# Latent state space stage taken in steps of two heads with both directions, the diagonal decay blocks added before the product

### What is the reference?

```python
def ssd_scan(x, dt, bm, cm, s0, with_out, A):          # SSD_CHUNK = 128
    def step(s, inp):
        xc, dtc, bc, cc = inp
        cum = jnp.cumsum(dtc * A, axis=1)
...
        seg = jnp.where(tri, cum[:, :, None] - cum[:, None, :], -jnp.inf)
        cb = jnp.einsum('btgn,bsgn->btsg', cc, bc)
        w = jnp.exp(seg) * cb[..., None] * dtc[:, None]
        y = (jnp.einsum('btsgh,bsghp->btghp', w, xc)
             + jnp.exp(cum)[..., None] * jnp.einsum('btgn,bghpn->btghp', cc, s))
        return s_new, y
```

### What does the change do?

A step is now two heads with both directions. Both directions' exponentials of the long blocks go into one full 256 x 256 weight `W` per head: the forward one fills the row of source chunk 0, the backward one that of source chunk 1. Each direction's short (diagonal) block goes to a buffer `other`. VectorE adds `other` to the two diagonal blocks of `W`, and multiplies the whole by `cb`, which is now stored once, full. TensorE multiplies two full source rows per head instead of, for each direction, one full row and one half row. `read` has four buffers, `W` three for twice the content.

```diff
-    W, read = K.take(NW, 2, 3 * P), K.take(2, 2, LAT)
+    W, other, read = K.take(NW, 2, LT, LAT), K.take(NW, 2, LT, P), K.take(4, 2, LAT)
...
-            for i, (g, q, d) in enumerate(pairs):
-                if i + 1 < n_pairs:
-                    enter(i + 1)
-                else:
-                    pe.wait_ge(*scaled.at(i + 1))
-                if i + 2 < n_pairs:
-                    pe.wait_ge(*exped.at(i + 1))
-                    spread(i + 2)
...
-                for e in range(2):
-                    pe.matmul(outs[e], state[:, g, d, mine[e]], read[:, i % 2, e, :], start=(d == 0), stop=False)
-                pe.wait_ge(*weighted.at(i + 1))
...
-                for e in range(2):
-                    pe.matmul(outs[e], xt[:, g % 2, sa, mine[e]], w[:, e, 0:LAT], start=False, stop=False)
-                for e in range(2):
-                    mm = pe.matmul(outs[e][:, tb * P:tb * P + P], xt[:, g % 2, sb, mine[e]], w[:, e, LAT:LAT + P], start=False,
-                                   stop=(d == 1))
+            for n in range(n_both):
...
+                for d in range(2):
+                    i = 2 * n + d
+                    if i + 1 < n_pairs:
+                        enter(i + 1)
+                    else:
+                        pe.wait_ge(*scaled.at(i + 1))
+                    if i + 2 < n_pairs:
+                        pe.wait_ge(*exped.at(i + 1))
+                        spread(i + 2)
+                    for e in range(2):
+                        pe.matmul(outs[e], state[:, g, d, mine[e]], read[:, i % 4, e, :], start=(d == 0), stop=False)
+                pe.wait_ge(*weighted.at(n + 1))
...
+                for s in range(LT):
+                    for e in range(2):
+                        mm = pe.matmul(outs[e], xt[:, g % 2, s, mine[e]], W[:, n % NW, e, s, :], start=False, stop=(s == 1))
...
-                dve.tensor_tensor(w, w, mid(cb[:, g % 2, d, :], 2), ALU.mult).then_inc(*weighted.up())
+                both = W[:, n % NW, :, :, :].rearrange("p e s t -> p e (s t)")
+                diagonal = both.rearrange("p e (x t) -> p e x t", t=P)[:, :, 0:4:3, :]
+                link(dve.tensor_tensor(diagonal, diagonal, other[:, n % NW, :, :, :], ALU.add))
+                dve.tensor_tensor(both, both, mid(cb[:, g % 2, :], 2), ALU.mult).then_inc(*weighted.up())
...
-                for d in range(2):
-                    for b, (s, t, _diag) in enumerate(SSD_BLOCKS[d]):
-                        ins = dve.tensor_copy(cb[:, g % 2, d, b * P:b * P + P],
-                                              K.bank[:, SIDE, s * LAT + t * P:s * LAT + t * P + P])
+                dve.tensor_copy(cb[:, g % 2, :], K.bank[:, SIDE, :]).then_inc(*masked.up())
...
-            for i, (g, q, d) in enumerate(pairs):
-                weigh(i)
-                if i + 1 < n_pairs:
-                    scale(i + 1)
...
+            for n in range(n_both):
+                scale(2 * n + 1)
+                weigh(n)
+                if n + 1 < n_both:
+                    scale(2 * n + 2)
...
+                if n % 2 == 0 and n >= 2:
+                    add(n // 2 - 1)
...
-                    act.activation(w[:, 0:LAT], K.bank[:, LONG + i % 2, e * LAT:e * LAT + LAT], ACT.Exp,
+                    act.activation(W[:, i // 2 % NW, e, sa, :], K.bank[:, LONG + i % 2, e * LAT:e * LAT + LAT], ACT.Exp,
...
-                    ins = act.activation(w[:, LAT:LAT + P], K.bank[:, SHORT + i % 2, e * P:e * P + P], ACT.Exp,
+                    ins = act.activation(other[:, i // 2 % NW, e, sb, :], K.bank[:, SHORT + i % 2, e * P:e * P + P], ACT.Exp,
```

More of the change, by code:

```diff
@@ L2180, in ssd_latent @@
     nc = K.nc
-    NW, PAIRS = 3, 8
+    NW, HEADS = 3, 4
     LONG, SHORT, ENTER, OUT, SIDE = 0, 2, 4, 5, 7
     FAR = 1e30
-    xt, cb = K.take(2, LT, 512), K.take(2, 2, 3 * P)
-    W, read = K.take(NW, 2, 3 * P), K.take(2, 2, LAT)
+    xt, cb = K.take(2, LT, 512), K.take(2, LT * LAT)
+    W, other, read = K.take(NW, 2, LT, LAT), K.take(NW, 2, LT, P), K.take(4, 2, LAT)
     sq, pick = K.take(8, LAT), K.take(64, dtype=F32R)
@@ L2191, in ssd_latent @@
     pairs = [(g, q, d) for g in range(SG) for q in range(4) for d in range(2)]
-    n_pairs = len(pairs)
+    n_pairs, n_both = len(pairs), len(pairs) // 2
     with nc.Block() as block:
@@ L2253, in _ @@
             enter(0)
-            for i, (g, q, d) in enumerate(pairs):
-                if i + 1 < n_pairs:
-                    enter(i + 1)
-                else:
-                    pe.wait_ge(*scaled.at(i + 1))
-                if i + 2 < n_pairs:
-                    pe.wait_ge(*exped.at(i + 1))
-                    spread(i + 2)
-                c, at = 4 * g + q, i % PAIRS
-                if d == 0 and c % 2 == 0 and c >= 4:
+            for n in range(n_both):
+                g, q, c = n // HEADS, n % HEADS, n
+                if c % 2 == 0 and c >= 4:
@@ L2264, in _ @@
                     pe.wait_ge(*added.at(c - 2))
-                (sa, _ta, _da), _between, (sb, tb, _db) = SSD_BLOCKS[d]
-                w = W[:, i % NW, :, :]
                 outs = [K.bank[SP * e:SP * e + SP, OUT + c // 2 % 2, (c % 2) * LAT:(c % 2) * LAT + LAT] for e in range(2)]
                 mine = [slice((2 * q + e) * SP, (2 * q + e) * SP + SP) for e in range(2)]
-                for e in range(2):
-                    pe.matmul(outs[e], state[:, g, d, mine[e]], read[:, i % 2, e, :], start=(d == 0), stop=False)
@@ L2271, in _ @@
-                pe.wait_ge(*weighted.at(i + 1))
-                if at == 0:
-                    pe.wait_ge(*kept.at(2 * g + 2))
-                for e in range(2):
-                    pe.matmul(outs[e], xt[:, g % 2, sa, mine[e]], w[:, e, 0:LAT], start=False, stop=False)
-                for e in range(2):
-                    mm = pe.matmul(outs[e][:, tb * P:tb * P + P], xt[:, g % 2, sb, mine[e]], w[:, e, LAT:LAT + P], start=False,
-                                   stop=(d == 1))
+                for d in range(2):
[9 more added lines that the diff above has]
+                        pe.matmul(outs[e], state[:, g, d, mine[e]], read[:, i % 4, e, :], start=(d == 0), stop=False)
@@ L2279, in _ @@
+                pe.wait_ge(*weighted.at(n + 1))
+                if q == 0:
+                    pe.wait_ge(*kept.at(2 * g + 2))
+                for s in range(LT):
+                    for e in range(2):
+                        mm = pe.matmul(outs[e], xt[:, g % 2, s, mine[e]], W[:, n % NW, e, s, :], start=False, stop=(s == 1))
                 mm.then_inc(*used.up())
                 if g + 1 < SG:
-                    if at == 1:
+                    if q == 0:
                         score(g + 1)
-                    if at == 3:
+                    if q == 1:
@@ L2284, in _ @@
                         turn(g + 1, 0)
-                    if at == 5:
+                    if q == 2:
                         turn(g + 1, 1)
-                if at == 7 and g:
+                if q == 3 and g:
                     total(g - 1)
@@ L2293, in _, with weigh @@
             link = Link(dve, vector_step)
-            def weigh(i):
-                g, q, d = pairs[i]
-                dve.wait_ge(*exped.at(i + 1))
+            def weigh(n):
+                g = n // HEADS
+                dve.wait_ge(*exped.at(2 * n + 2))
                 dve.wait_ge(*masked.at(g + 1))
-                w = W[:, i % NW, :, :]
-                dve.tensor_tensor(w, w, mid(cb[:, g % 2, d, :], 2), ALU.mult).then_inc(*weighted.up())
+                both = W[:, n % NW, :, :, :].rearrange("p e s t -> p e (s t)")
+                diagonal = both.rearrange("p e (x t) -> p e x t", t=P)[:, :, 0:4:3, :]
+                link(dve.tensor_tensor(diagonal, diagonal, other[:, n % NW, :, :, :], ALU.add))
+                dve.tensor_tensor(both, both, mid(cb[:, g % 2, :], 2), ALU.mult).then_inc(*weighted.up())
             def scale(i):
@@ L2304, in scale @@
                 dve.wait_ge(*enters.at(i + 1))
-                if i >= 2:
-                    dve.wait_ge(*used.at(i - 1))
-                dve.tensor_tensor(read[:, i % 2, :, :], K.bank[:, ENTER, :].rearrange("p (e t) -> p e t", e=2),
+                if i >= 4:
+                    dve.wait_ge(*used.at(i // 2 - 1))
+                dve.tensor_tensor(read[:, i % 4, :, :], K.bank[:, ENTER, :].rearrange("p (e t) -> p e t", e=2),
                                   mid(ct[:, g, :], 2), ALU.mult).then_inc(*scaled.up())
@@ L2312, in mask @@
                 if g >= 2:
-                    dve.wait_ge(*weighted.at(PAIRS * (g - 1)))
-                for d in range(2):
-                    for b, (s, t, _diag) in enumerate(SSD_BLOCKS[d]):
-                        ins = dve.tensor_copy(cb[:, g % 2, d, b * P:b * P + P],
-                                              K.bank[:, SIDE, s * LAT + t * P:s * LAT + t * P + P])
-                ins.then_inc(*masked.up())
+                    dve.wait_ge(*weighted.at(HEADS * (g - 1)))
```

(32 more changed lines are left out.)

### What does the profiler show before the change?

One profiled execution on the slowest core, in us unless ns is written; L12 is line 12 of the kernel. 1 busy time (PEld: TensorE's weight loads), 2 busy tenths in 40 slices (PEclk: granted clock), 3 DMA queues, 4 the chain that ended last, 5 costly groups with the idle time before them and its releaser, 6 DMA issues. The chain is left out here.

```text
span 1865.6 us, 26426 instructions
## 1 busy us (share of the span) xinstructions
PE 1727.5 (93%) x10196; PEld 1470.9 (79%) x10196; DVE 1348.5 (72%) x2530; ACT 852.7 (46%) x1499; POOL 55.4 (3%) x113
## 2 busy tenths in 40 slices
PE   4899998668999999999898899999999899999997
PEld 3788876456788888877687776988888898999997
DVE  6777783457799999967996467669985545865594
ACT  2624334634554453226454455433344466665541
POOL 0900000000000000000000000000000000000000
PEclk9999998879999999999999999999999999999998
DMA  8343341013123224643564200535454554443452
GB/s 310 116 152 114 125 133 38 1 35 135 57 102 101 91 91 153 231 158 125 163 198 158 91 1 13 169 114 157 148 173 161 184 164 147 133 137 127 147 158 80
DMA packets 65462, 237.45 MB, mean 127 GB/s; under 512 B 7423, under 2 KB 8888, under 8 KB 65080
## 3 DMA queue, kind: packets, MB, share of 16 engines
q1 hardware_dynamic: 63416, 233.13, 38.0%
q10 hardware_dynamic: 1920, 2.63, 0.4%
HBM read 234.41 MB, written 1.05 MB: 126 GB/s over the span
## 5 line engine op out<-in xcount | busy, mean ns | idle before, releaser
L458 PE MATMUL banks<-m,weights_high 128*128 128x256 f32 (+1 forms) x4336 | 1048.6, 335 | 44.9 <-DVE weights_low L491 33.4
L458 PEld LDWEIGHTS banks<-m,weights_high 128*128 128x128 f32 x4336 | 740.6, 193 | 138.9 <-issue 29.3
L458 PE MATMUL banks<-m,weights_low 128*128 128x256 f32 (+1 forms) x2168 | 717.9, 331 | 0.0
L491 DVE TENSOR_TENSOR weights_low<-weight_ring,weights_high 128x1024 fp32r<-128x1024 f32 x293 | 355.9, 1223 | 236.6 <-ACT weights_high L486 235.7
L458 PEld LDWEIGHTS banks<-m,weights_low 128*128 128x128 f32 x2168 | 417.1, 192 | 37.5
L486 ACT ACTIVATE weights_high<-weight_ring 128x1024 fp32r<-128x1024 f32 x293 | 309.1, 1057 | 261.4 <-PE banks L458 216.4
L623 DVE SCALAR_TENSOR_TENSOR m<-m,columns 128x189 f32<-128x189 f32 (+4 forms) x856 | 322.0, 454 | 19.3 <-ACT m L563 19.2
L762 DVE SCALAR_TENSOR_TENSOR m<-weight_ring,m 128x1024 bf16<-128x1024 f32 x184 | 225.1, 1223 | 19.0 <-DMA weight_ring<-in_weights 13.3
L562 ACT ACTIVATE m<-banks,columns 128x512 f32<-128x512 f32 (+1 forms) x120 | 83.2, 694 | 299.0 <-PE banks L458 298.8
L458 PE MATMUL banks<-m,weight_ring 128*128 128x256 f32 x704 | 152.1, 379 | 0.0
L458 PEld LDWEIGHTS banks<-m,weight_ring 128*128 128x128 f32 x704 | 133.7, 190 | 18.1
(11 more groups left out here) (381 smaller groups left out, 1645.4 us busy)
## 6 DMA issues: line engine op xcount, KB each, us to landing
weight_ring<-in_weights SPq DMA_DIRECT2D x433, 512.0 KB, 3.6
x<-in_tokens SPq DMA_DIRECT2D x1, 2048.0 KB, 14.6
m<-in_cmp_w SPq DMA_DIRECT2D x1, 2048.0 KB, 7.5
m<-in_cond SPq DMA_DIRECT2D x2, 512.0 KB, 4.6
out<-x ACTq DMA_DIRECT2D x8, 128.0 KB, 1.9
columns<-in_columns SPq DMA_DIRECT2D x1, 633.0 KB
m<-in_rg_w ACTq DMA_DIRECT2D x1, 512.0 KB, 3.4
m<-in_spatial_w ACTq DMA_DIRECT2D x1, 512.0 KB
```

The source lines that it names most:

```text
L458: mm = pe.matmul(out, lhsT, rhs, start=p.start and i == 0, stop=p.stop and i == len(passes) - 1)
L491: dve.tensor_tensor(w_lo[:, g % PARTS, :], K.ring[:, PLACE[PRODUCT_BLOCKS[g]] % RING, :], w_hi[:, g % PARTS, :].bitcast(F32), ALU.subtract ...
```

### What were the times without the change?

| | before |
|---|---|
| median of 3 runs | 1867.65 us (1866.35 to 1869.01) |
| profiled execution, its own time | 1867.31 us |
| its span | 1865.6 us |
| TensorE busy, whole span | 1727.5 us, 93% |
| VectorE / ScalarE busy, whole span | 1348.5 us, 72% / 852.7 us, 46% |
| first and last start of the 32 `weigh` products (line 2300) | 1070.3 and 1154.6 us |
| granted TensorE clock, 1068 to 1077 us / 1077 to 1155 us | 0.62 / 1.00 |
| DMA traffic from 1068 to 1155 us | at most 2 GB/s |

### What was predicted before the run?

The prediction took TensorE to set the pace in the stage: 10.2 us saved, less 2 for VectorE holding it back, less 1.5 for filling and emptying, is 6.7 us, so 1861.0 us, range 1857 to 1866.

### Did it help?

The kernel now needs 0.61% more time.

The changed kernel took 1879.19 us, median of 4 runs (1875.02 to 1880.7), against 1867.0 us before: a ratio of 1.0061 (95% interval 1.0042 to 1.0079), so it is slower by about 12 us. Its profiled execution took 1879.33 us, with a span of 1877.6 us.

A forecast was written before the change was run, and what follows sets the result against it.

The forecast's parts named there:

- TensorE sets the pace in this stage, and its removed work counts: In the stage TensorE is busy 22.00 of 22 us; removing half-row block products, 0.32 us a pair, saves 10.2 us.
- VectorE's weighing costs 1.83 us for a step, no more than before: On VectorE, one 1.22 us product and a 0.61 us addition replace two 0.95 us products: 1.83 instead of 1.90 us.
- VectorE holds TensorE back in every second step, 2 us in all: VectorE's two scales, add and weighing take 5.0 us against a 4.8 us step, costing about 0.25 us each, 2 us.
- Filling and emptying the stage costs 1.5 us: First block products wait for a second pair of exponentials and the last weighing is longer: together 1.5 us.
- The way to the other side: Loop enter, scale, joint weighing, block products closes each step; TensorE waits about 1 us in 16 steps: 1874 us; slower 0.10.

### Why was the prediction wrong?

The forecast was 1861.0 us (1857 to 1866), faster with a chance of 0.73; measured were 1879.19 us. The main cause: ScalarE works through its queue in order, and in 12 of the 16 steps side work stands between the exponentials of the two directions that waits for the step before. A copy of turned inputs or a root (8 steps) waits for TensorE's work behind the previous block products; squares (7 steps, three of them with a copy too) wait for VectorE's add behind the previous weighing. With weighing for both directions at once, the weighing and the block products of a step wait for exponentials that wait for that. In the timeline the loop is closed: 5.78 us from block products to block products, through turn, copy, exponentials, addition and multiplication with nothing overlapping. The two later steps without such side work took 4.15 and 4.16 us, the others 5.78 to 7.25 us. With only this side work moved behind the second exponentials the changed kernel took 1860.16 us, 19 us less.

Point by point:

- **TensorE sets the pace in this stage, and its removed work counts.** Right as far as it went: once the loop was open, a step took 4.96 us, where the forecast had 4.8 us and some waiting for VectorE. But the saving needs TensorE to stay the limit. In the changed kernel it was busy for 19.68 of 22 us instead of all 22.00.
- **VectorE's weighing costs 1.83 us for a step, no more than before.** Nearly right: 1.22 us for the product, 0.69 us (not 0.61) for the addition. Half of 1.22 us was too little: in the kernel before, 512 elements took 0.687 us, 768 took 0.952 and 1024 took 1.223, so I estimate 0.15 us for each instruction beside some 1.05 us per 1000 elements of a partition. What was missed is that these 1.9 us lie on the loop: with the addition left out, and with it that part of the decays, the change took 1864.92 us, 14 us less.
- **VectorE holds TensorE back in every second step, 2 us in all.** This is the step that failed. The reasoning followed VectorE's queue through two scales, an add and a weighing, and took its operands to be there in time. They were not: VectorE sat idle for 13.4 us before the additions, in 12 of 16 steps, until ScalarE's exponentials were done, and TensorE's weight loads for the block products then waited 14.0 us for VectorE, in 15 of 16 steps. The stretch from the first weighing to the last, which was to shrink by 8.2 us (10.2 less 2), grew by 6.0 us (84.3 to 90.3). A step became 6.02 us instead of 5.52. ScalarE's share, 13.34 of 22 us busy, had been read as room to spare; but what counted was what stood in its queue ahead of the second exponentials. The Trainium skill, page "Perfetto Trace Analysis", section "Tensor Engine Instruction (MATMUL, LD_WEIGHTS)", calls the execution queues of ScalarE and VectorE strict FIFO; the trace of the changed kernel agrees: TensorE had the rows for the second direction's exponentials ready at 1104.25 us, but ScalarE, idle for 2.68 us before the copy, took them only behind the copy, from 1107.72 us.
- **Filling and emptying the stage costs 1.5 us.** Too low: it was 5.2 us. The first joint product needs the exponentials of both directions, with two copies between them. It began 12.8 us after the stage's table load instead of 9.3, and from the last product's end to the next stage's first activation it took 10.0 us instead of 8.3. Some 1.9 us of the first is not the change's: the kernel with the side work moved has the same instructions up to there and began its first joint product after 10.9 us, at a granted clock of 1.00 in the stage's first 2 us where the change's profile has 0.50. Filling and emptying (5.2 us), the stretch between the weighings (6.0 us) and the longer last product (0.3 us) make the 11.4 us of the stage, within rounding.
- **The way to the other side.** It was named as a loop through enter, scale, joint weighing and block products, closing in every step, 1874 us. A loop did close, in 12 of 16 steps, but through another member, ScalarE; that the measured 1879 us lies near 1874 is no support for the loop that was named. The order of VectorE's and TensorE's work had been followed, that of ScalarE's had not.

The changed kernel with its side work moved gains 6.0 us, 1860.16 us against 1866.16, near the 6.7 us of the forecast. Not all of that is the change's: the same move on the kernel before gives 1862.33 us. In this better order the change is worth 2.2 us by the medians, and 4.5 us by the profiled length of the stage (96.8 against 101.3 us). How much of the 2.3 us between the two figures is spread of the runs stays open. So does the split of the 19 us between the loop through the block products and the one through VectorE's add: the side work was only moved as a whole.

That the joint wait, without any new work, does this was shown on the kernel before: with the forward pair's weighing also waiting for the backward pair's exponentials, it took 1890.69 us, 24.5 us more. Before the change the same side work stood in the same places, but the forward pair's products needed only its own exponentials, so TensorE had work while ScalarE waited; there the order cost 3.8 us by the medians, 1.6 us by the profiled length of the stage.

### What carries over to other kernels?

When two steps are merged into one that waits for both, go through every in-order queue and list what stands between the two halves: anything there that waits for the previous step's output closes a loop, however idle that engine looks by its share. Add up that loop (here 5.78 us) and set it beside the busiest engine's work in a step (here some 4.8 us as an estimate, the 5.4 of before less 0.64 for the removed products, and 4.96 us measured with the loop open): the longer one sets the step. Do it for each kind of step, since here the loop ran through different engines by the kind of side work. Such side work belongs behind the last thing that the joint step waits for; moving it added no work and turned a loss of 12 us into a gain of 6.

### What was not expected of the hardware?

- TensorE's busy time did not tell two paces apart. From 1099 to 1121 us it read 22.00 of 22.00 us both for the kernel before and for the same kernel with the side work moved, while a step fell from 5.52 to 5.38 us (181 and 184 matmul instructions in the stretch). The Trainium skill, page "Trainium Kernel Development and Optimization", section "Performance Expectations", calls matmul busy time a bad metric for how close a kernel is to roofline, because matmuls are pipelined. These two traces agree in so far as the same busy time stood beside two lengths of a step.
- The granted clock at the stage's start differed between executions of the same instructions. The changed kernel and the one with its side work moved are the same up to their second joint product, and in both TensorE had been idle for 4.06 us before the stage's first matmul. Busy time by stretch, the first 2 us from the table load, the change first (the third figure from the right is the clock):

```profile
1061.53:1063.53 2.00, 0.74 (x3) 0.74 (x4) 1.14 (x7) 1.28 (x1) 0.00 (x0) 0.50 0.00 0
...
1059.62:1061.62 2.00, 0.73 (x7) 0.72 (x7) 1.15 (x7) 1.28 (x1) 0.00 (x0) 1.00 0.00 0
```

0.50 is the lower of the two levels (1.2 GHz), 1.00 the upper (2.4 GHz). From 1068 to 1077 us the mean was 0.50 with the change, 0.81 with the side work moved and 0.62 before. The first joint product began 12.8 us after the table load with the change and 10.9 with the side work moved, the second 20.4 and 17.3 us after it. So of the 17.5 us between these two profiled stages 3.2 us arose where the instructions are the same, and the rest, some 14 us, behind it. In the kernel before, the clock was 1.00 in these first 2 us as well. The change's first step lasted 7.6 us (1074.33 to 1081.94), against 5.98 us for later steps of the same place in a group; in the kernel before, the first step (1071.83 to 1081.07 us, backward product to backward product) took 9.2 us. What the clock is worth in the medians was not measured.
